# Layer 1 attention: the reciprocal denominators are spread by GpSimd copies and turned ahead of the value products

**Profiler page.** How to read it: one execution, slowest core, us unless ns; L and a number is a source line. 1 busy time by engine, 2 the same in 40 slices (tenths; PEclk the granted TensorE clock), 3 DMA queues, 4 the chain that set the end, 5 groups by cost and what they waited for, 6 DMA issues and landing times.

```text
span 2891.1 us, 45654 instructions
## 1 busy us (share of the span) xinstructions
PE 2831.2 (98%) x19355; PEld 2575.7 (89%) x19355; DVE 1011.7 (35%) x2127; ACT 643.0 (22%) x1344; POOL 702.9 (24%) x424
## 2 busy tenths in 40 slices
PE   8999999999989999999999999999999999999998
PEld 6866676667779999999999999879999999999998
DVE  3022256766562432222222251374332222222225
ACT  3022212766541200000000031274210000000004
POOL 1421000111322222222222332133222222222220
PEclk9999999999999999999999999999999999999999
DMA  6764210210631111111111112100111111111111
GB/s 202 208 178 139 69 30 28 82 31 2 175 112 46 43 44 44 46 50 51 44 44 45 44 45 49 41 16 16 45 44 44 44 44 45 44 44 44 44 59 62
DMA packets 205901, 179.79 MB, mean 62 GB/s; under 512 B 36730, under 2 KB 186287, under 8 KB 205106
## 3 DMA queue, kind: packets, MB, share of 16 engines
q1 hardware_dynamic: 195184, 144.20, 16.9%
q0 software_dynamic: 7616, 30.14, 3.4%
q10 hardware_dynamic: 2898, 2.54, 0.3%
HBM read 162.44 MB, written 19.51 MB: 63 GB/s over the span
## 4 chain that ended last, share of the span: by engine, by line
PE 94%; DVE 4%; ACT 1%; issue 1%; POOL 0%; DMA 0%; ACTq 0%; DVEq 0%; POOLq 0%
PE ps L2212 54%; PE ps L598 8%; PE ps L2248 4%; PE ps L2228 4%; PE ps L594 3%; PE ps L1481 2%; PE ps L1494 2%; PE ps L1517 2%; PE ps L2866 2%; PE ps L736 1%; PE ps L2630 1%; PE ps L2496 1%; PE ps L2615 1%; PE ps L2598 1%; PE ps L1138 1%
## 5 line engine op out<-in xcount | busy, mean ns | idle before, releaser
L2212 PE MATMUL ps<-spot,w_hi 128*128 128x368 f32 (+1 forms) x6156 | 1185.3, 327 | 1.4 <-DVE arena L2339 0.7
L2212 PEld LDWEIGHTS ps<-spot,w_hi 128*128 128x128 f32 x6156 | 1035.5, 188 | 2.3 <-DVE arena L2339 1.3
L2212 PE MATMUL ps<-spot,w_lo 128*128 128x368 f32 (+1 forms) x3132 | 686.0, 327 | 0.0
L2212 PEld LDWEIGHTS ps<-spot,w_lo 128*128 128x128 f32 x3132 | 537.3, 188 | 0.0
L2188 POOL CAST w_hi<-arena 128x2048 fp32r<-128x2048 f32 x79 | 154.2, 1952 | 1342.3 <-DMA arena<-in_w_gate_up 762.1
L2189 POOL TENSOR_TENSOR w_lo<-arena,w_hi 128x2048 fp32r<-128x2048 f32 x78 | 363.2, 4656 | 6.3
L2339 DVE TENSOR_TENSOR arena<-arena,ps 128x368 f32<-128x368 f32 (+1 forms) x312 | 147.2, 528 | 424.9 <-PE ps L2212 353.8
L598 PE MATMUL ps<-arena 128*128 128x368 f32 (+1 forms) x768 | 242.5, 474 | 1.5 <-DVE arena L1309 1.5
L2437 ACT ACTIVATE arena<-arena 128x1088 f32<-128x1088 f32 x44 | 49.0, 1113 | 831.4 <-DVEq L2453 831.4
L598 PEld LDWEIGHTS ps<-arena 128*128 128x128 f32 x768 | 145.5, 192 | 88.2 <-issue 4.9
L2457 DVE TENSOR_TENSOR arena<-arena,ps 128x368 f32<-128x368 f32 x132 | 62.4, 528 | 443.4 <-PE ps L2212 438.2
(11 more groups left out here) (460 smaller groups left out, 3031.6 us busy)
## 6 DMA issues: line engine op xcount, KB each, us to landing
arena<-in_w_gate_up SPq DMA_DIRECT2D x88, 512.0 KB, 4.4
arena<-in_w_down SPq DMA_DIRECT2D x22, 1024.0 KB, 4.9
arena<-in_cache_nsa_slc_kv SPq DMA_DIRECT2D x112, 128.0 KB, 2.7
arena<-in_cache_nsa_cmp_kv SPq DMA_DIRECT2D x109, 128.0 KB, 2.4
arena<-in_w_in_even SPq DMA_DIRECT2D x9, 1024.0 KB, 7.0
x_spill<-arena POOLq DMA_DIRECT2D x1, 4352.0 KB, 12.9
arena<-in_x_prompt SPq DMA_DIRECT2D x8, 512.0 KB, 6.4
arena<-in_cmp_w_k POOLq DMA_DIRECT2D x16, 256.0 KB, 4.4
```

Source lines behind the costliest of these rows:

```text
L2212: mm = nc.tensor.matmul(ps[:, 3 * s + j, 0:b - a], w, x[:, a:b], start=m == 0, stop=m == len(order) - 1)
```

**Starting point.**

- median of 3 runs: 2893.95 us (2893.56 to 2914.05)
- span of the profiled execution: 2891.1 us
- PE busy: 2831.2 us (98%)
- chain of waits that ended last: PE 94%, DVE 4%, ACT 1%, issue 1%
- POOL busy: 702.9 us (24%)
- granted PE clock: 9 tenths or more in all 40 slices

**Reference program.**

```python
def odd_layer(x, pos0, swa_buf, out_len, p):
    norm_g, w_in, w_out, sinks = p
    h = rmsnorm(x, norm_g)
    q, kv = split_cols(h @ w_in, (SWA_WIDTH, SWA_KV_WIDTH))          # 16 query heads, 2 key/value heads of 64
    kv_all = concatenate([swa_buf, kv])
    o = banded_attention(q, kv_all, pos0, SWA_WINDOW=128, slopes, sinks)
    x = x + o.reshape(b, L, SWA_WIDTH) @ w_out

def masked_softmax(s, mask, sink):
    m = maximum(max(s), sink)
    e = exp(s - m)
    den = sum(e) + exp(sink - m)
    return e / den
```

**Modification.** The column of reciprocal denominators is no longer broadcast into four matrix products with the identity. Instead GpSimd copies each unit's four columns to a buffer of 128 x 256 (`widen`; two buffers take turns), and PE turns that buffer with two transposes. These now come ahead of the value products and not behind them. ACT, which copies the result, waits for the transposes and for the values. GpSimd's copies are put between its passes over the sample scores, the split of the first panel is cut into four pieces with a copy ahead of each half piece, and the remaining copies, up to the last unit, follow the split. The splitting of the attention output comes behind them in GpSimd's program, as before.

```diff
+        den_wide = [cst[:, 128 + 256 * k:384 + 256 * k].rearrange("p (i t) -> p i t", i=2) for k in range(2)]
@@ swa_pe
                 u = unit_at(n - 3)
                 if u is not None:
                     r, i2 = U1[u]
+                    after_attn(pe, "s", u + 1)
+                    if u >= 2:
+                        after_attn(pe, "o", u - 1)
+                    for ii in range(2):
+                        mm = nc.tensor.transpose(ps[:, 6 + u % 2, (2 + ii) * P:(3 + ii) * P], den_wide[u % 2][:, ii], ident[:])
+                    mm.then_inc(sem("at_ot"), 1)
                     for ii in range(2):
                         pe.wait_ge(sem(f"sw_copied{ii}"), u + 1)
-                    if u >= 2:
-                        after_attn(pe, "o", u - 1)
...
                     mm.then_inc(sem("at_pv"), 1)
-                    after_attn(pe, "s", u + 1)
-                    for ii in range(2):
-                        for g in range(G):
-                            k = 2 * ii + g
-                            mm = nc.tensor.matmul(ps[g * HD:(g + 1) * HD, 6 + u % 2, (2 + ii) * P:(3 + ii) * P],
-                                                  den6[u % 6][:, k:k + 1].to_broadcast([P, HD]), ident[:], start=True, stop=True)
-                    mm.then_inc(sem("at_ot"), 1)
@@ swa_dve
-                    v.reciprocal(dn, dn).then_inc(sem("at_s"), 1)
+                    v.reciprocal(dn, dn).then_inc(sem("sw_root"), 1)
@@ swa_act
                     after_attn(act, "ot", u + 1)
+                    after_attn(act, "pv", u + 1)
@@
+        SUB_AFTER, SCALE_AFTER, SPLIT_AFTER = 5, 9, 16
+
+        def split_parts(pool, E, between):
+            n = E.dense
+            E.dense += 1
+            s = n % WSLOTS
+            pool.wait_ge(wd_ready[s], wd_count[n])
+            raw, lo = w_raw[s], w_lo[s]
+            for k in range(4):
+                part = slice(k * 2 * WCOL, (k + 1) * 2 * WCOL)
+                between(2 * k)
+                E.chain(nc.gpsimd.tensor_copy(w_hi[s][:, part], raw[:, part]))
+                between(2 * k + 1)
+                i = nc.gpsimd.tensor_tensor(lo[:, part], raw[:, part], w_hi[s][:, part].bitcast(F32), ALU.subtract)
+            i.then_inc(w_split, 1)
@@ swa_pool
+            widened = [0]
+
+            def widen(upto):
+                while widened[0] < upto:
+                    u = widened[0]
+                    pool.wait_ge(sem("sw_root"), u + 1)
+                    if u >= 2:
+                        after_attn(pool, "ot", u - 1)
+                    nc.gpsimd.tensor_copy(den_wide[u % 2].rearrange("p i (g e) -> p (i g) e", g=G),
+                                          den6[u % 6].unsqueeze(2).to_broadcast([P, 2 * G, HD])).then_inc(sem("at_s"), 1)
+                    widened[0] += 1
+
+            pool.wait_ge(sem("sd_pool"), 1)
+            widen(SUB_AFTER)
             pool.wait_ge(sem("sd_dve"), 1)
             for b in range(0, NB, 2):
                 i = nc.gpsimd.tensor_tensor(...)          # subtract
+                if b == 2:
+                    widen(SUB_AFTER + 1)
             i.then_inc(sem("sd_pool"), 1)
+            widen(SCALE_AFTER)
             pool.wait_ge(sem("sd_dve"), 2)
             for b in range(0, NB, 2):
                 i = nc.gpsimd.tensor_tensor(...)          # mult
+                if b == 2:
+                    widen(SCALE_AFTER + 1)
             i.then_inc(sem("sd_pool"), 1)
-            split_weights(pool, E, 1)
+            split_parts(pool, E, lambda k: widen(SPLIT_AFTER + k + 1))
+            widen(len(U1))
             pool.wait_ge(sem("sw_scored"), POS["values"] + 1)
             ...                                           # then o_hi, o_lo of head pairs 0 to 6, as before
```

**Effect.** Run time went up by 0.7%.

| | before | changed | ratio (95% interval) |
|---|---|---|---|
| median beside each other, first series | 2893.56 us (2892.34 to 2914.05) | 2918.38 us (2902.41 to 2923.24) | 1.007 (1.0052 to 1.0087) |
| span of the profiled execution | 2891.1 us | 2911.0 us (its own time 2912.81 us) | |

The changed kernel is slower, by less than 1%. In brackets stand the lowest and the highest time, or the interval; the quotient of the two medians alone is 1.0086. In the changed kernel's trace L2599 are the query-key products (rows L2598 before), L2616 the transposes of the exponentials (L2615), L2626 the transposes that make the denominators (in the place of L2638), L2635 the value products (L2630), L2829 GpSimd's new copies, L2857 and L2860 its casts and remainders of the attention output (L2820 and L2823). L2228, the opening of the output projection, kept its number.

The account below looks back on a forecast made before the run. The prediction took PE as the limit in the attention and the output projection. About 8 us saved against some 17 us of new wait made it about 8.5 us slower, clock 1 or 2 us more: 2904 us, range 2895 to 2912.

Parts of the forecast that it names:

- The saving on PE: In the attention: two transposes (0.21 us) replace four identity products (0.47 us), 0.26 us less for each of 32 units, about 8 us.
- The new wait: At the output projection: PE waits some 17 us for GpSimd's late casts, seven at 4.03 us each.
- The half clock: At the output projection: a lower granted clock while PE waits may add 1 or 2 us.
- The sum: Whole kernel: some 17 us of wait eats the 8 us saved, leaving it about 8.5 us slower; predicted 2904 us.
- the mechanism: GpSimd's program: all 32 copies precede the attention output's splitting, which starts after the last reciprocal; PE waits some 17 us.

**Why the kernel became slower, and where the prediction fell short.**

The main cause, shown from both sides: GpSimd executes its program in order, and the change put the copies for all 32 units of the attention ahead of the splitting of the attention output into a high and a low part. That splitting, 28 us of work for seven head pairs which before ran mostly under the attention, now started only after the last unit's reciprocal, and the output projection on PE, which needs one head pair after the other, got one every 4.03 us instead of every 1.0 us. With the copies put between the pieces of the splitting and everything else of the change kept, the kernel took 2883.90 us, 9.5 less than before; with the splitting alone made late in the kernel before, by one wait, it took 2909.85 us, 16.4 more. In an execution whose feed-forward networks ran as before, that order cost 16.5 us behind the attention, the attention saved 5.9 us, and the kernel was 11.0 us slower. The medians of the first series, 2893.56 and 2918.38 us, differ by 24.8 us. The one execution of that series that was profiled shows a further 9.5 us in layer 0's network, ahead of all changed code; what the slower ones lost isn't shown.

- **The saving on PE** was forecast as 0.26 us a unit, 8 us in all. The attention became 5.9 us shorter (130.1 to 124.2). Two transposes with the step to the next shape take 0.31 us where the identity products took 0.53 (1903.67 to 1904.20 us of the trace before): 0.22 us for a unit, which would be 7.0 for 32 units like this one. The forecast had 0.21 and 0.47 us, without that step. It also read, from ten microseconds, that PE has gaps of 0.17 to 0.33 us only: over the whole attention PE waited 9.6 us before, up to 1.6 at a time. Its waits add up to as much after (9.7 us): one copy came late behind GpSimd's pass over the sample scores and cost 1.0 us, and the waits for DVE became 0.9 us less. Elsewhere the copies, 0.40 us each, didn't hold PE up, as forecast.
- **The new wait** was forecast as some 17 us, from seven casts at 4.03 us and 1 us of work for each head pair. The casts took 25.3 us, as forecast, and the eighth head pair ended 25.8 us after the projection's start, 17.8 us later than at 1.0 us for each. The profile's waits show only 10.7 us of it, because PE's granted clock was 0.50 from 1991.7 us on and its work for a head pair grew from 1.0 to about 2 us.
- **The half clock** was forecast to add 1 or 2 us. Behind the last cast PE still ran three head pairs' work at half clock, from 2009.50 to 2015.11 us, 5.6 us instead of 3.0: 2.6 us. In three later profiles the clock was at half for 20.5 us instead of 23.9, and the projection was 1.3 to 1.9 us shorter.
- **The sum** was forecast as 8.5 us, with the clock about 10. An execution in which both feed-forward networks ran at the pace of before had a span 11.0 us longer (2902.1 against 2891.1): attention -5.9, projection +16.5, layer 0's network +1.5, the rest -1.1. So the mechanism was right, and the predicted 2904 us is about what such executions take: four times of the changed kernel lie from 2902.41 to 2903.93 us. That the sum came so close is in part luck: the saving was 2 us smaller than forecast.
- **The step that failed** is one that isn't in the sum: the prediction took it, without a word, that the rest of the kernel takes in each execution what it took in the trace before, and put any difference there at nothing. The median was 2918.38 us, above the range's end of 2912. In its place the runs showed two paces of the products in a feed-forward network at the same granted clock of 1.00, 164.4 or 166.7 ns a product; the slow one costs 9.5 us in layer 0's network (748.8 against 739.3 us) and 7.1 us in layer 1's (588.4 against 581.3). Three profiles of the changed kernel show one slow network each, with spans of 2908.1 to 2911.0 us; one shows none. The four times from 2917.43 to 2923.24 us, which make this median, were not profiled. Two slow networks would give about 2919 to 2921 us, an estimate from the fast execution (2902.1 us) and the two prices, so this fits them but isn't shown. Half clock hardly explains them: the mean granted clock of three of the four was 0.990 to 0.992, that of the 2902.41 us run 0.991, and a difference of 0.001 is some 3 us of such a span. The highest time of the kernel before, 2914.05 us, lay 20 us above its others and was a hint of such a scatter that the range ignored. A second series of the same kernel had a median of 2907.62 us, inside the range, and none of its times, nor of two later ones, was above 2911.83.
- **What stays open** is why the slow pace was so frequent with the changed kernel: ten of its 14 times are at 2909.89 us or above, while of 19 times of the kernel before two are above 2897.1 us. Layer 0's network is over before the first changed instruction runs, and the same program showed it fast and slow, so no instruction of the change can slow that network within an execution. Nor is the pace itself new: the kernel before ran at 166.7 ns in its output projection, and with its splitting made late it ran there at 164.4 ns. With the copies put between the pieces of the splitting, and the same transposes and copies, no time was above 2886.05 us. Whether the late splitting favours the slow pace in layer 1's network, or the shares are chance, wasn't settled.

**What to carry to other kernels.**

When work is added to an engine that looks idle, follow its program in order past the added work: what stands behind it now waits for the last of the additions, and an engine that is 24% busy can still hand over its results too late. Put the additions between the pieces of the later work, as late as their users allow. And when single times of a kernel scatter by more than the effect that is forecast, the range has to hold that scatter, however sure the mechanism is.

**What the runs showed of the hardware.**

- A stream of products of 128 x 368 and 128 x 352 ran at one of two steady paces, 164.4 or 166.7 ns each, at a granted clock of 1.00. The same program showed both for a whole network in different executions, and one execution could have both: the kernel before ran at 166.7 ns in its projection (302 products in 50 us) and at 164.4 ns in both networks. In all seven profiles each network kept one pace from 1040 to 1710 us and from 2200 to 2640 us, by the means of stretches of 30 us. The Trainium skill, in "TensorE: Matmul & The Clock Gate", Part 1 ("Wait — 56ns, not 53.3ns?"), gives the columns divided by 2.4 GHz plus about 2.5 ns for back-to-back products; as an estimate from that page that is 153.6 ns for the mean of 362.7 columns. Both paces here, with operands in fp32r and a weight load for each product, lie above it.
- In the changed kernel PE's granted clock went to 0.50, the level of 1.2 GHz, at 1991.7 us, within a wait of 2.76 us, and stayed there until 2015.6 us; in these 23.9 us PE worked 14.82 us, and each later wait was 1.85 us. It came back after PE had run on without a wait since 2009.50 us. In three later profiles of this kernel, and in the kernel before with its splitting made late, the stretch was 20.5 us long.
